# Reordering a decoder mixer's projections, taps and conv output around its attention steps

**Profile.** One profiled execution on the slowest core, in us unless ns is written; L12 is line 12 of the kernel. 1 busy time (PEld: TensorE's weight loads), 2 busy tenths in 40 slices (PEclk: granted clock), 3 DMA queues, 4 the chain that ended last, 5 costly groups with the idle time before them and its releaser, 6 DMA issues.

```text
span 1018.2 us, 14743 instructions
## 1 busy us (share of the span) xinstructions
PE 976.5 (96%) x5288; PEld 825.1 (81%) x5288; DVE 655.5 (64%) x934; ACT 515.1 (51%) x692; POOL 10.3 (1%) x23
## 2 busy tenths in 40 slices
PE   7999999999988999999999999999998799999997
PEld 5988888888766888888888888887887579888885
DVE  3555656779766656565685565658897675565655
ACT  3554455544854545445445454454358645545451
POOL 0000000000000000000000000000000000000000
PEclk9999999999989999999999999999999999999999
DMA  8665566573322555556656555573732426565551
GB/s 282 211 202 188 183 205 207 180 245 126 125 81 88 195 184 196 194 177 207 206 167 203 182 192 198 173 255 129 248 125 84 139 88 229 165 206 176 196 206 41
DMA packets 123234, 180.25 MB, mean 177 GB/s; under 512 B 5696, under 2 KB 97984, under 8 KB 122432
## 3 DMA queue, kind: packets, MB, share of 16 engines
q1 hardware_dynamic: 122912, 178.45, 52.9%
q0 software_dynamic: 288, 1.34, 0.4%
HBM read 178.72 MB, written 1.05 MB: 177 GB/s over the span
## 4 chain that ended last, share of the span: by engine, by line
PE 83%; DVE 11%; ACT 4%; issue 2%; DMA 1%; SPq 0%; DVEq 0%
PE bank L509 26%; PE bank L511 13%; PE ybank L460 9%; PE ybank L466 9%; PE ybank L464 8%; DVE acc L1167 4%; DVE w_lo L1017 2%; PE bank L432 2%; PE bank L439 2%; PE bank L436 2%; PE bank L398 2%; PE bank L493 2%; PE bank L489 1%; PE bank L495 1%; ACT w_hi L802 1%
## 5 line engine op out<-in xcount | busy, mean ns | idle before, releaser
L1017 DVE TENSOR_TENSOR w_lo<-raw,w_hi 128x2048 fp32r<-128x2048 f32 x162 | 371.1, 2291 | 253.5 <-ACT w_hi L802 253.3
L802 ACT ACTIVATE w_hi<-raw 128x2048 fp32r<-128x2048 f32 x162 | 309.5, 1911 | 250.4 <-PE bank L511 112.1
L509 PE MATMUL bank<-xT,w_hi 128*128 128x512 f32 x1152 | 401.0, 392 | 0.0
L511 PE MATMUL bank<-xT,w_lo 128*128 128x256 f32 x1152 | 323.7, 281 | 0.0
L509 PEld LDWEIGHTS bank<-xT,w_hi 128*128 128x128 f32 x1152 | 216.3, 188 | 47.3
L511 PEld LDWEIGHTS bank<-xT,w_lo 128*128 128x128 f32 x1152 | 216.7, 188 | 1.5
L460 PE MATMUL ybank<-w_hi,yT_hi 128*128 128x512 f32 x416 | 168.3, 405 | 8.5 <-DVE yT_lo L1286 7.3
L466 PE MATMUL ybank<-w_hi,yT_lo 128*128 128x512 f32 x416 | 164.5, 395 | 0.0
L464 PE MATMUL ybank<-w_lo,yT_hi 128*128 128x512 f32 x416 | 163.9, 394 | 0.0
L460 PEld LDWEIGHTS ybank<-w_hi,yT_hi 128*128 128x128 f32 x416 | 79.3, 191 | 26.8 <-issue 10.9
L466 PEld LDWEIGHTS ybank<-w_hi,yT_lo 128*128 128x128 f32 x416 | 79.1, 190 | 18.8
(11 more groups left out here) (121 smaller groups left out, 952.0 us busy)
## 6 DMA issues: line engine op xcount, KB each, us to landing
raw<-in_ffn_in SPq DMA_DIRECT2D x176, 512.0 KB, 4.7
raw<-in_ffn_out SPq DMA_DIRECT2D x88, 512.0 KB, 3.9
raw<-in_w_in SPq DMA_DIRECT2D x40, 512.0 KB, 4.5
raw<-in_w_o SPq DMA_DIRECT2D x16, 512.0 KB, 3.7
gb<-in_ln_gb SPq DMA_DIRECT2D x6, 1024.0 KB, 7.1
raw<-in_w_in SPq DMA_DIRECT2D x4, 520.0 KB, 5.0
out_dram<-xn SPq DMA_DIRECT2D x2, 512.0 KB, 2.6
cst<-in_consts POOLq DMA_DIRECT2D x1, 800.0 KB, 6.7
```

Of the source, the lines that this page charges most:

```text
L509: eng.matmul(dst[:, :], wh[:, k, g, cols], xT[:, kk, :, :].rearrange("p a n -> p (a n)"), start=kk == 0, stop=False, skip_group_check=True)
L511: m = eng.matmul(dst[:, SEQ:2 * SEQ], wl[:, k, g, cols], xT_hi[:, kk, :], start=False, stop=kk == KT - 1, skip_group_check=True)
L802: eng.activation(w_hi[:, s, 0:width], raw[:, s, 0:width], ACT.Copy).then_inc(hi_done, 1)
L1017: eng.tensor_tensor(w_lo[:, s, 0:width], raw[:, s, 0:width], w_hi[:, s, 0:width].bitcast(F32), ALU.subtract).then_inc(lo_done, 1)
```

**Timings so far.**

- median of 3 runs: 1018.14 us (1017.46 to 1018.5)
- profiled execution: 1020.3 us, span 1018.2 us
- TensorE matmul busy: 976.5 us (96%)
- VectorE busy: 655.5 us (64%)
- ScalarE busy: 515.1 us (51%)
- one `split_lo` (L1017) on VectorE: 2291 ns mean, 162 times
- one `split_hi` (L802) on ScalarE: 1911 ns mean, 162 times
- chain that ended last: PE 83%, DVE 11%, ACT 4%

**Reference program.**

```python
proj = x @ w_in
a_val, a_gate, bq, bk, bv, bf, cq, ck, cv = jnp.split(proj, SPLIT_POINTS, axis=-1)
y_a = conv_module(a_val, a_gate, ...)      # val*sigmoid(gate) -> causal depthwise conv, 31 taps -> LN -> silu
y_b = forgetting_attention(bq, bk, bv, bf + f_bias)   # 4 heads of 64, logits + cumulative log_sigmoid
y_c = dilated_attention(rope(cq) * HEAD_DIM ** -0.5, rope(ck), cv)     # 8 heads of 64, three dilated masks
y = jnp.concatenate([y_a, y_b, y_c], axis=-1) @ w_o
```

**Patch.** The forget values and gate logits (now unit 6) are projected ahead of the dilated values (now units 7 and 8, into the banks of the keys), and the log gates are made before the steps, their products with the mask on ScalarE. The conv input is transposed between the two query units. In the steps the conv comes after the last pair, its output is transposed in step 7, and units 13 and 14 swap their rows of the output projection. VectorE normalises both heads of a pair; the low half of a pair's values and the masks stand first in its step. Taps and filling are dealt out anew.

```diff
-SLOTS = [("pair", 0), ("pair", 1), ("pair", 2), ("pair", 3), ("pair", 4), ("conv", 0), ("pair", 5)]
+SLOTS = [("pair", 0), ("pair", 1), ("pair", 2), ("pair", 3), ("pair", 4), ("pair", 5), ("conv", 0)]
...
-FILL = {0: ([(8, 0, 0), (8, 0, 1), (8, 1, 0), (8, 1, 1)], [], [], []),
-        1: ([(9, 0, 0)], [(9, 0, 1)], [(9, 1, 0)], []),
-        2: ([(9, 1, 1)], [(10, 0, 0)], [(10, 0, 1)], []),
-        3: ([(10, 1, 0)], [(10, 1, 1)], [(11, 1, 0)], []),
-        4: ([(11, 1, 1)], [(11, 0, 0)], [(11, 0, 1)], []),
+FILL = {0: ([(9, 0, 0), (9, 0, 1), (9, 1, 0)], [], [], []),
+        1: ([(9, 1, 1)], [], [(10, 0, 0)], []),
+        2: ([(10, 0, 1)], [(10, 1, 0)], [(10, 1, 1)], []),
+        3: ([], [(11, 1, 0)], [(11, 1, 1)], []),
+        4: ([(11, 0, 0)], [(11, 0, 1)], [], []),
         5: ([(12, 0, 0)], [(12, 0, 1)], [(12, 1, 0)], []),
-        6: ([(12, 1, 1)], [(13, 0, 0)], [(13, 0, 1)], []),
-        7: ([], [(13, 1, 0)], [], [(13, 1, 1), (14, 0, 0), (14, 0, 1), (14, 1, 0), (14, 1, 1)])}
+        6: ([], [], [], [(12, 1, 1)]),
+        7: ([(13, 0, 0), (13, 0, 1)], [(13, 1, 0), (13, 1, 1), (14, 0, 0), (14, 0, 1), (14, 1, 0), (14, 1, 1)], [], [])}
...
-HI_AT = {0: 10, 1: 11, 3: 12, 4: 13, 5: 14, 6: 15}
-FV_STEP, FL_STEP, LG_STEP, FQ_STEP = 1, 2, 3, 3
-BEGIN_AT = {2: 1, 4: 0}
-
-WO_KT = {11: (4, 5), 12: (6, 7), 13: (0, 1), 14: (2, 3)}
+HI_AT = {0: 11, 2: 12, 4: 13, 5: 14, 6: 15}
+FQ_STEP = 3
+BEGIN_AT = {1: 1, 3: 0}
+
+WO_KT = {11: (4, 5), 12: (6, 7), 13: (2, 3), 14: (0, 1)}
...
-for _where, _n in [(("unit", 5), 5), (("unit", 6), 6), (("unit", 7), 7)] + \
-        [(("step", s), n) for s, n in enumerate((4, 1, 1, 2, 4))]:
+for _where, _n in [(("unit", 4), 3), (("unit", 6), 3), (("unit", 8), 5), (("unit", 9), 3)] + \
+        [(("step", s), n) for s, n in enumerate((3, 1, 4, 1, 4, 3))]:
...
@@ TensorE
+                halves(2, ybank[0:2], unit_used, conv_input_T)
+                halves(4, ybank[2:4], unit_used)
+                rotated_T(l, range(2), unit_used)
+
+                wait_unit(l, b + 6)
+                for t in range(T):
+                    project(bank[t][:, 0:FVF], 6 % RING, 0, t, FVF, KT).then_inc(proj_done, 1)
+
+                eng.wait_ge(rope_mul, count(rope_mul, l, 2 * T))
+                halves(7, ybank[2:4], unit_used, lambda: rotated_T(l, range(2, 4), None))
...
+                        if s == CONV_SLOT + 1 and i == 1:
+                            conv_y_T(l)
...
@@ ScalarE
+                eng.wait_ge(lf_ready, count(lf_ready, l, 1))
+                for h in range(FOX_H):
+                    for t, cols in enumerate((slice(0, P), slice(P, CAUSAL))):
+                        e = eng.activation(lg[:, h, cols], tri_after[:, cols], ACT.Copy, scale=lf[:, t, h:h + 1])
+                e.then_inc(lg_ready, 1)
+                for t in range(T):
+
+                    eng.wait_ge(proj_done, count(proj_done, l, 4 * T + t + 1))
+                    eng.activation(cv[:, t, :], ybank[2 + t][:, :], ACT.Copy).then_inc(cv_ready, 1)
...
-                    if kind == "pair":
-                        normalise_even(p)
...
@@ VectorE
                 for s in range(STEPS):
                     kind, p = SLOTS[s] if s < len(SLOTS) else ("none", 0)
+                    y_split_lo(l, s)
                     if kind == "pair":
                         mask_and_max(l, 2 * p)
                         mask_and_max(l, 2 * p + 1)
-                    y_split_lo(l, s)
                     if s == CONV_SLOT:
                         conv_norm_first(l)
-                    if s - 1 in HI_AT:
+                    if s - 1 in HI_AT and s < CONV_SLOT:
                         split_lo(l, b, HI_AT[s - 1])
                     step_taps = TAPS_AT.get(("step", s), ())
                     if kind == "pair":
                         inverse(l, 2 * p)
+                        normalise(l, 2 * p)
                         taps(l, step_taps[:1])
                         inverse(l, 2 * p + 1)
-                        normalise_odd(l, p)
+                        normalise(l, 2 * p + 1)
                         taps(l, step_taps[1:])
...
                     if s == CONV_SLOT + 1:
+                        split_lo(l, b, 14)
                         eng.wait_ge(yaT_hi_done, count(yaT_hi_done, l, 1))
                         eng.tensor_tensor(yT_lo[:, 0:CB, :], bank[2][:, :].rearrange("p (k n) -> p k n", k=CB),
                                           yT_hi[:, 0:CB, :].bitcast(F32), ALU.subtract).then_inc(yaT_ready, 1)
-                y_split_lo(l, STEPS)
+                        split_lo(l, b, 15)
```

More of the change, by code:

```diff
@@ L65 @@
 PAIRS = HEADS // 2
-FILL = {0: ([(8, 0, 0), (8, 0, 1), (8, 1, 0), (8, 1, 1)], [], [], []),
[4 rows of a table removed]
+FILL = {0: ([(9, 0, 0), (9, 0, 1), (9, 1, 0)], [], [], []),
[3 more added lines that the diff above has]
+        4: ([(11, 0, 0)], [(11, 0, 1)], [], []),
         5: ([(12, 0, 0)], [(12, 0, 1)], [(12, 1, 0)], []),
[2 rows of a table removed]
+        6: ([], [], [], [(12, 1, 1)]),
+        7: ([(13, 0, 0), (13, 0, 1)], [(13, 1, 0), (13, 1, 1), (14, 0, 0), (14, 0, 1), (14, 1, 0), (14, 1, 1)], [], [])}
 ORDER = [part for step in range(STEPS) for group in FILL[step] for part in group]
-FIRST = {u: next(p for p in ORDER if p[0] == u) for u in range(8, 15)}
-LAST = {u: [p for p in ORDER if p[0] == u][-1] for u in range(8, 15)}
-HI_AT = {0: 10, 1: 11, 3: 12, 4: 13, 5: 14, 6: 15}
-FV_STEP, FL_STEP, LG_STEP, FQ_STEP = 1, 2, 3, 3
-BEGIN_AT = {2: 1, 4: 0}
-WO_KT = {11: (4, 5), 12: (6, 7), 13: (0, 1), 14: (2, 3)}
+FIRST = {u: next(p for p in ORDER if p[0] == u) for u in range(9, 15)}
+LAST = {u: [p for p in ORDER if p[0] == u][-1] for u in range(9, 15)}
+HI_AT = {0: 11, 2: 12, 4: 13, 5: 14, 6: 15}
+FQ_STEP = 3
+BEGIN_AT = {1: 1, 3: 0}
+WO_KT = {11: (4, 5), 12: (6, 7), 13: (2, 3), 14: (0, 1)}
 Y_KT = (4, 5, 6, 7, 2, 3)
@@ L91 @@
 _tap = 1
-for _where, _n in [(("unit", 5), 5), (("unit", 6), 6), (("unit", 7), 7)] + \
-        [(("step", s), n) for s, n in enumerate((4, 1, 1, 2, 4))]:
+for _where, _n in [(("unit", 4), 3), (("unit", 6), 3), (("unit", 8), 5), (("unit", 9), 3)] + \
+        [(("step", s), n) for s, n in enumerate((3, 1, 4, 1, 4, 3))]:
     TAPS_AT[_where] = range(_tap, _tap + _n)
     _tap += _n
-assert len(ORDER) == 28 and len(TAPS_AT) == 8
+assert len(ORDER) == 24
 assert sum(len(r) for r in TAPS_AT.values()) == CONV_K - 1
@@ L219, in trunk @@
         zeros_ready = sem("zeros_ready")
-        fv_zeroed = counted("fv_zeroed", T)
         sum_begun = counted("sum_begun", 3 * T * HALVES)
@@ L259, in trunk @@
         rden_done = counted("rden_done", HEADS)
-        p_even = counted("p_even", PAIRS)
-        p_odd = counted("p_odd", PAIRS)
+        p_ready = counted("p_ready", HEADS)
         pT_psum = counted("pT_psum", HEADS)
@@ L351, in mixer @@
                 for g, col in enumerate((COL_CONV, COL_CQ, COL_CK, COL_CV, COL_FQK)):
-                    if col == COL_FQK:
+                    if col == COL_CV:
                         load_gb(l, 1)
-                        view = raw[:, 8 % RING, :].rearrange("p (k n) -> p k n", k=KT)
-                        load_unit(l, 8, view, w_l[:, :, COL_FV:COL_FV + FVF])
+                        view = raw[:, 6 % RING, :].rearrange("p (k n) -> p k n", k=KT)
+                        load_unit(l, 6, view, w_l[:, :, COL_FV:COL_FV + FVF])
                     for half in range(2):
-                        u = 2 * g + half + (col == COL_FQK)
+                        u = 2 * g + half + (g >= 3)
                         view = raw[:, u % RING, 0:UNIT].rearrange("p (k n) -> p k n", k=4)
@@ L579, in scores @@
                 if s == 0:
-                    eng.wait_ge(cv_ready, count(cv_ready, l, T))
+                    eng.wait_ge(fv_ready, count(fv_ready, l, T))
+                    eng.wait_ge(fz_ready, count(fz_ready, l, T))
                 elif SLOTS[s - 1][0] == "pair":
                     eng.wait_ge(mx_ready, count(mx_ready, l, 2 * SLOTS[s - 1][1] + 2))
-                else:
-                    eng.wait_ge(cln_ready, count(cln_ready, l, T))
                 if kind == "conv":
@@ L620, in conv_y_T @@
             def conv_y_T(l):
-                eng.wait_ge(pT_ready, count(pT_ready, l, 2 * PAIRS - 2))
+                eng.wait_ge(pT_ready, count(pT_ready, l, 2 * PAIRS))
                 eng.wait_ge(ya_ready, count(ya_ready, l, 1))
@@ L629, in probs_T @@
                 h = 2 * p + i
[L630 to L633, removed]
+                eng.wait_ge(p_ready, count(p_ready, l, h + 1))
                 if h > 0:
                     eng.wait_ge(pT_ready, count(pT_ready, l, h))
-                if p == PAIRS - 1:
-                    eng.wait_ge(yaT_ready, count(yaT_ready, l, 1))
                 transposes(bank[2], [prob[:, h % 4, j * P:(j + 1) * P] for j in range(3)]).then_inc(pT_psum, 1)
@@ L649, in values @@
                 if p >= DIL_H // 2:
-                    eng.wait_ge(fv_ready, count(fv_ready, l, T))
                     v, n = fv, 2 * p - DIL_H
```

(120 more changed lines are left out.)

**Estimate beforehand.** TensorE was taken to bound the mixer: 13 us of waits and clock plus about 3 us of small waits, against 8 us and 2 us of clock, saves 6 to 7 us per layer, 13 in all: 1005 us, between 996 and 1015.

**Effect.** Change in run time: -1.3%.

The changed kernel takes 1006.98 us (median of 4 runs, 1003.21 to 1008.5) against 1018.32 us before it on the same chip, so the medians lie 11.3 us apart. The ratio over all executions, which is not the quotient of the two medians, is 0.9867 with a 95% interval of 0.9843 to 0.9891: it is faster, and clear of the noise. The profiled execution took 1008.5 us with a span of 1006.7 us; the span of before was 1018.2 us.

What follows compares the result with a forecast made beforehand.

Steps and rivals of the forecast that it cites:

- unit 11: Step 3: a new TensorE wait of about 2.5 us for the low half of a pair's values, behind the previous step's taps.
- The new waits: In the mixer's steps per layer: waits the change would bring on TensorE, 8 us, with 2 us of clock.
- unit 12: Step 5: a new TensorE wait of 2 us for the low half of a pair's values, behind the previous step's taps.
- the forget keys: Step 4: a new TensorE wait of 1 us.
- the last tap: A new TensorE wait of 1 to 2 us for the last conv tap.
- two copies of probabilities: At the two copies of the last probabilities, with no filling between them: a new wait of 1.2 us.
- the first three terms: New waits expected per layer: about 2.5 us ahead of unit 11, 2 us ahead of unit 12, 1 us for forget keys.
- the clock: Behind each of three old waits per layer: lower granted clock, about 1.7 us of work lost apiece, 5 us per layer.
- the three old waits: Per layer before: 3.6 us for conv output's low half, 2.5 us for last taps, 2.1 us for log-gate products; 8.2 us.
- The slower outcome: VectorE's taps stretch the steps, four new waits each pass 3 us and lower the clock: 1024 us; chance of slower 0.09.

**Why the prediction was nearly right, and where it missed.**

The forecast was 1005 us in a range of 996 to 1015 us; the measured time is 1006.98 us.

- **The main cause is the place of the conv.** Before, TensorE waited 3.6 us in each layer ahead of the last unit of the output projection, for the low half of the conv output (the remainder of its split into a rounded and a low part). The prediction said that this wait would go when the conv comes behind the last pair and its output is used last, behind other output products. It went. In the changed kernel without its last three taps, the conv put back between the last two pairs took the time from 1006.48 to 1019.45 us, on two chips where the kernel before took 1020.55 and 1020.92 us. So the gain was gone, and two waits per layer around the conv were back, of 4.2 and 3.2 us. In the kernel before, the conv moved behind the last pair together with the low half of a pair's values moved ahead of the masks brought 1020.55 down to 1012.31 us; no run moved the conv alone there.
- **The early log gates** were to take away 2.1 us of waiting per layer. With their products alone put back on VectorE, the kernel took 1011.54 us and TensorE waited 2.2 us per layer for them: right. But without the conv's place they bring nothing on balance. With the conv put back, the conv waits were 0.6 and 0.7 us per layer longer than in the kernel before, and a wait of 1.4 us for unit 11, the first of the output projection, was new; together that is more than the 2.1 us. That the thinner filling lengthened them is argued, not shown by a run of its own.
- **The order in VectorE's step** is the second condition. With the masks put back ahead of the low half of a pair's values, the kernel took 1015.47 us. Taken away one at a time, the conv's place costs 13.0 us, this order 8.5 us and the early products 4.6 us, by medians beside which the kernel before took 1018.32 to 1020.92 us. The sum is more than the 11.3 us gained, so the parts depend on each other. VectorE's second normalisation and the earlier transposes of the conv input were not tried alone.
- **The new waits** were named one by one: 2.5 us for unit 11, 2 us for unit 12, 1 us for the forget keys, 1 to 2 us for the last tap, 1.2 us for two copies of probabilities, 8 us in all. Measured per layer: 1.43, 0.77, none, 1.71 and 1.25 us; with two copies that were not counted (0.67 and 0.58 us) it is 6.4 us. The mechanism was right for units 11 and 12, that the low half of a pair's values stands behind the taps of the step before: in step 3 its subtraction starts at 276.64 us, as the three taps end, and with the masks put ahead of it both waits grew by 1.1 us. The sizes of the first three terms were too large.
- **The step that failed is the clock.** The prediction took each of the three old waits to be followed by about 1.7 us of work lost to a lower clock, 5 us in each layer. In layer 0 that was so (5.1 us); in layer 1 the waits of 2.1 and 2.5 us left the granted clock at 1.00, and only behind the longest was it lower (1.7 us lost). So less could be won there than forecast, and after the change the clock still falls in step 6, to 0.67 and 0.65 over 10 us in layer 0. Of the 13 us forecast, about 6.4 us were waits and 6 us clock; the two traces show 10.5 us from waits and 1.7 us from the clock. Two misses of opposite sign, new waits priced too dear and clock priced too high, met near the right sum: the closeness of the number is in part luck.
- The matmuls in the low stretch stand 0.43 us apart (305.36 and 305.79 us) and 0.23 us at full clock. The Trainium skill, page "TensorE: Matmul & The Clock Gate", section "What's actually happening", says that the clock is at one of two levels only, 1.2 or 2.4 GHz; the trace agrees, 0.43 us being near twice 0.23, and a share such as 0.67 over 5 us is then a mean of both.
- **The slower outcome did not come:** it asked for four new waits of 3 us, and the longest one after the change was 1.7 us.

**What to carry to other kernels.**

In a chain of fixed orders the gain of a move is the wait that ends last where it acts, and the first thing to look for is independent work to put between a late result and its first use; here that was two parts of the output projection (2.8 us) between the conv's transposes and its product, with the conv behind the last pair, and without it the whole gain was lost. A wait that is taken away may uncover another under it, as one of 1.84 us stood under the 1.71 us for the last tap: ahead of each removal, look at what the next engine in line is doing at that time. A short instruction that another engine waits for can be worth putting ahead of longer ones, here a subtraction of 0.42 us ahead of masks of about 1.2 us: the delay of 1.1 us per wait also went with more time at the lower clock.

**What the runs showed of the hardware.**

- Behind the same waits at the same place the granted clock fell in one layer and not in the other: behind the wait for the log gates of 2.11 and 2.12 us it was 0.74 and 1.00, behind the wait for the last tap of 2.50 and 2.51 us it was 0.72 and 1.00 (layers 0 and 1 of the kernel before). In the changed kernel, waits of 1.71, 0.67 and 0.58 us in step 6 stood ahead of 0.67 and 0.65; with the log-gate products put back on VectorE the same three waits stood ahead of 1.00 in both layers. Four executions of the changed kernel show the spread too: spans of 1006.7, 1006.7, 1003.7 and 1001.4 us at mean clocks of 0.992, 0.992, 0.994 and 0.999. For this kernel the clock's cost is best forecast as a spread of some 5 us (an estimate from these four spans), not as a fixed price per wait.
- ScalarE took the copy of the probabilities up at 299.41 us, only when its split of 297.61 us with 1.90 us was through, though TensorE's transposes had begun at 297.71 us and taken 0.49 us (the changed kernel without its last three taps). The Trainium skill, page "PSUM — Partial Sum Buffer", section "Engine vs sequencer instructions", says that ScalarE's and VectorE's queues are strictly first in, first out; the trace agrees, with 1.84 us of TensorE's time as the price.
